# A scan's first level over half the columns, and two instructions moved within its period

**Profile.** One profiled execution on the slowest core, in us unless ns is written; L12 is line 12 of the kernel. 1 busy time (PEld: TensorE's weight loads), 2 busy tenths in 40 slices (PEclk: granted clock), 3 DMA queues, 4 the chain that ended last, 5 costly groups with the idle time before them and its releaser, 6 DMA issues. The chain is left out here.

```text
span 2059.7 us, 54932 instructions
## 1 busy us (share of the span) xinstructions
PE 1880.9 (91%) x23436; PEld 1170.9 (57%) x23436; DVE 1154.1 (56%) x2299; ACT 786.5 (38%) x2059; POOL 589.9 (29%) x733
## 2 busy tenths in 40 slices
PE   6999999999999999999989968888988888888698
PEld 3555655435544544554434357777777777777343
DVE  4534433214584668104244267778877777777674
ACT  3211111114325553222001156556666555665332
POOL 0111111013303332000222145545555554554011
PEclk9999999999999999999999989999999999999899
DMA  8300010640013766744653143454433333333742
GB/s 346 123 21 21 25 38 0 259 181 31 31 34 88 216 175 178 216 143 139 212 166 114 67 118 105 128 140 114 117 90 106 98 103 100 102 104 82 240 153 89
DMA packets 269781, 247.60 MB, mean 120 GB/s; under 512 B 92769, under 2 KB 226145, under 8 KB 266082
## 3 DMA queue, kind: packets, MB, share of 16 engines
q1 hardware_dynamic: 269538, 244.09, 38.7%
HBM read 164.32 MB, written 79.69 MB: 118 GB/s over the span
## 5 line engine op out<-in xcount | busy, mean ns | idle before, releaser
L1019 PE MATMUL ps<-xt,w_slab 128*128 128x512 f32 (+1 forms) x800 | 297.5, 526 | 0.0
L1019 PEld LDWEIGHTS ps<-xt,w_slab 128*128 128x128 f32 x800 | 148.3, 190 | 146.3 <-issue 122.6
L2229 PE MATMUL ps<-XU,TT_second 64*64 64x128 f32 x3840 | 171.7, 282 | 22.0 <-ACT XU L1983 10.0
L1914 POOL TENSOR_TENSOR bk<-feat,growth 128x256 f32<-128x256 f32 x160 | 121.6, 781 | 196.0 <-ACT growth L1967 196.0
L2196 PE MATMUL ps<-ar,bk 64*64 64x192 f32 (+1 forms) x1280 | 132.5, 321 | 31.9 <-DVE XG L2092 14.5
L645 PE MATMUL ps<-h,fgo 128*128 128x512 f32 x320 | 141.8, 598 | 2.4 <-PEq L202 2.4
L2199 PE MATMUL ps<-ar,bk 64*64 64x192 f32 (+1 forms) x1280 | 136.3, 329 | 1.0 <-issue 1.0
L2229 PEld LDWEIGHTS ps<-XU,TT_second 64*64 64x64 f32 x3840 | 114.4, 134 | 37.4 <-DVE TT_second L2111 18.1
L2071 DVE COPY_PREDICATED W<-mask,ps 128x128 f32<-128x128 int32 x320 | 102.2, 319 | 35.7 <-PE ps L2229 23.9
L1560 PE MATMUL ps<-w_last,gated 128*128 128x512 f32 x256 | 113.4, 602 | 1.2 <-DVE gated L1651 1.2
L2111 DVE STREAM_TRANSPOSE TT_second<-W 128x256 f32<-128x256 f32 x240 | 105.6, 440 | 5.6
(11 more groups left out here) (304 smaller groups left out, 4306.2 us busy)
## 6 DMA issues: line engine op xcount, KB each, us to landing
feat<-feature_scratch SPq DMA_DIRECT2D x160, 256.0 KB
feature_scratch<-k_feats SPq DMA_DIRECT2D x64, 320.0 KB, 5.1
feature_scratch<-k_feats SPq DMA_DIRECT2D x24, 640.0 KB, 6.7
k_feats<-in_modw SPq DMA_DIRECT2D x8, 1536.0 KB, 6.7
w_slab<-in_rwin SPq DMA_DIRECT2D x24, 512.0 KB, 6.9
V<-v_token_scratch SPq DMA_DIRECT2D x320, 32.0 KB, 2.6
fgo<-in_modw SPq DMA_DIRECT2D x8, 1024.0 KB, 8.1
fw_slab<-in_fwin SPq DMA_DIRECT2D x16, 512.0 KB, 4.5
```

What stands on the lines that cost most here:

```text
L1019: mm = pe.matmul(ps[:, bank, 0:n], (w1t if i is None else w[:, i % 2])[:, k, :], src[:, k, a:a + n], start=k == 0, stop=k == KT - 1)
L1914: g.tensor_tensor(d4(bk[s][:, :, slot, :]), fe(every, lo, 768), d4(E3[s][:]), ALU.mult).then_inc(op_ready, 1)
L2229: mm = pe.matmul(of_pos(4, b)[to, :, b, :], TT_second[at_, b, :], XU[s][at_, :, b, :], start=True, stop=True)
```

**Old kernel.**

- time, median of 3: 2058.18 us (2055.63 to 2059.86)
- profiled execution: time, span: 2061.55 us, 2059.7 us
- TensorE matmul busy: 1880.9 us (91%)
- VectorE busy: 1154.1 us (56%)
- ScalarE busy: 786.5 us (38%)
- GpSimd busy: 589.9 us (29%)
- first and last running sum of the scan start at: 1188.0 and 1882.6 us
- 1188 to 1900 us: TensorE, VectorE, ScalarE, GpSimd busy: 606.03, 552.58, 427.29, 372.70 us

**Task.**

```python
def step(s, inp):
    r_t, w_t, k_t, v_t, a_t, b_t = inp
    sa = jnp.einsum('bhij,bhj->bhi', s, a_t)
    s = s * w_t[:, :, None, :] + sa[..., None] * b_t[:, :, None, :] + v_t[..., None] * k_t[:, :, None, :]
    return s, jnp.einsum('bhij,bhj->bhi', s, r_t)
```

**Patch.** The first level's masked copy takes only those columns that level 1 can change (every second one), as the later levels do, in place of all 256: the mask shrinks to 128 columns, and the source `AT` gets two columns of padding, so that the same view can be taken of it. On VectorE the two running sums of chunk c+3 move ahead of the level-4 copy and transpose of chunk c+1. On ScalarE `first_n(…, 1)` moves from behind `second_x8` to right behind `sa(…, 0)`.

```diff
-NMASK = 256 + 128 * len(LEVELS)
+NMASK = 128 + 128 * len(LEVELS)
...
-    AT = [sb(f"AT{s}", [P, B4, CK]) for s in two]
+    AT_cols = [sb(f"AT{s}", [P, B4 * CK + 2]) for s in two]
...
+    AT = [blocks(t) for t in AT_cols]
...
                 if Q_:
                     sa(j, c, 0)
+                if A_:
+                    first_n(j, c + 2, 1)
                 if B_:
                     second_x8(j, c + 1)
-                if A_:
-                    first_n(j, c + 2, 1)
                 if Q_ and is_lat(c):
                     y(j, c, 0)
...
             def first_mt1(j, cc):
                 s = par(cc)
                 v.wait_ge(aa, count("act_first", j, cc, AA["at1"]))
-                v.copy_predicated(flat(XU1[:, 0]), mask[:, 0:256], flat(AT[s][:])).then_inc(da, 1)
+                v.copy_predicated(changed(XU1.rearrange("p x b t -> p (x b t)"), 1), runs(mask[:, 0:128], 1), changed(AT_cols[s], 1)).then_inc(da, 1)
...
             def period(j, c, ahead):
                 A_, B_, Q_ = c + 2 >= 0 and (ahead or c + 2 < NCH), c + 1 >= 0 and (ahead or c + 1 < NCH), c >= 0
-                if B_:
-                    second_w(j, c + 1, 4)
-                    second_tt(j, c + 1, 4)
                 if ahead or c + 3 < NCH:
                     cums(j, c + 3)
                 if j == 0 and c == -2:
                     masks()
+                if B_:
+                    second_w(j, c + 1, 4)
+                    second_tt(j, c + 1, 4)
                 if A_:
                     first_x(j, c + 2, 0)
...
-    smask = np.concatenate([np.repeat(tab_levels[0][:, ::-1], 2, axis=1).reshape(P, 256)] + [level_cols(m, k) for m, k in zip(tab_levels[1:], LEVELS)], axis=1)
+    smask = np.concatenate([level_cols(tab_levels[0][:, ::-1], 1)] + [level_cols(m, k) for m, k in zip(tab_levels[1:], LEVELS)], axis=1)
```

More of the change, by code:

```diff
@@ L2069, in masked @@
             def masked(k, bank):
-                lo = 256 + LEVELS.index(k) * 128
+                lo = 128 + LEVELS.index(k) * 128
                 return v.copy_predicated(changed(W_cols[k], k), runs(mask[:, lo:lo + 128], k), pair_changed(bank, 256, k))
```

**Estimate beforehand.** TensorE was taken to work nearly all the time, waiting only for named VectorE or ScalarE products. Costs of 33 us less 20 us of savings gave +13 us, cut to +8 us for slack: 2066 us, range 2040 to 2088.

**Outcome.** New time over old: 1.017, so slower.

The changed kernel takes 2096.01 us (2086.83 to 2099.16, 4 runs) against 2056.9 us of the kernel before on the same chip: ratio 1.017, 95% interval 1.0144 to 1.0196. It is slower by about 39 us. All ratios here are worked out from the single runs and not from the medians, so the two can differ by a thousandth or so.

What follows compares the result with a forecast made beforehand.

Steps and rivals of the forecast that it cites:

- the delay: Running sums ahead of level 4's masked copy on VectorE: XU and TensorE's level 4 about 0.3 us late in 60 periods, 18 us.
- the load waits: Where VectorE's sums wait for feature loads (19 times), level 4 no longer runs inside the wait: about 0.8 us each, 15 us.
- I count 15 us of the 26: First level's copy over 128 columns, ahead of the M1 transpose: 329 ns less over 80 chunks is 26 us, 15 us counted.
- the 5 us for ScalarE's move: Moving G's second half into a stretch where ScalarE idles for the level-8 copy brings the second R copy sooner: 5 us gained.

**Why the prediction was right on the side and wrong on the size.**

**The main cause.** Putting VectorE's running sums ahead of the level-4 copy and transpose makes ScalarE's XU, TensorE's level 4 and what follows late in nearly every period. That edit alone took the kernel from 2056.22 to 2086.46 us; with it undone, the rest of the change took 2056.07 us. In the changed kernel ScalarE waited for level 4's copy ahead of XU in 68 of 79 periods (39.5 us; none before), and TensorE's wait for XU went from 8.6 to 62.2 us. The sums' new place accounts for 30 us of the 39 us. The ratio of the changed kernel (1.0144 to 1.0196) and that of the sums alone (1.0128 to 1.0183) overlap, and their scans took 733.5 and 731.0 us from the first to the last first-level copy, so nothing shows that the other two parts cost anything.

**Right: the delay.** The prediction had level 4's copy 0.70 us later, half of it absorbed by XU's slack, and 0.3 us a period at TensorE, 18 us over the 60 periods without a wait for loads. In the traces the copy moved by 0.82 us and TensorE's level 4 by 0.45 us, taking one period of each. With the collision (below) taken away in both orders, the scan grew by 24.2 us over 79 distances, 0.31 us each; 16.3 us of it fell on the 53 in which the sums waited for no load. The copy moved by more than 0.70 us since the second sum became longer, 557 ns in the median in place of 396. With the sums alone moved, it took 0.56 us or more in the 60 periods in which it overlapped a GpSimd operation and at most 0.40 us in the other 20.

**Too large: the load waits.** The prediction added 15 us, 0.8 us each, for periods in which the sums wait for their features and level 4 can no longer run inside the wait. In the pair of kernels without a collision, the 26 distances with such a wait grew by 8.0 us, again 0.31 us each. So a load wait added nothing to the common delay. For the order the prediction had 33 us in all, and 30 us was measured. That this fits is in part luck: it had too much for the loads and nothing for the collision.

**The step that failed: "I count 15 us of the 26" for the narrower copy.** This credited the first level's copy over 128 columns with 329 ns less in each of 80 chunks and called 15 us of that gained. With the narrower copy as the only change the kernel took 2055.76 us against 2056.22 us: it was worth nothing, and without its 15 us and the 5 us for ScalarE's move the forecast is over 30 us slower. The step failed twice. First, the duration: the prediction took 319 ns from the later levels' copies, a mean over levels. By their timeline rows level 2's copy, which takes columns in runs of two, needs 0.41 to 0.46 us, and those in runs of four and more 0.23 to 0.31 us (kernel before). The new copy takes single columns, and its shortest was 447 ns against 446 ns for the old one over 256 columns. Second, the worth: when the copy was fed from PSUM with a zero mask, at the sums' old place, its mean fell from 639 to 451 ns, TensorE's wait for M1 fell from 12.5 to 2.4 us, and the kernel took 2056.38 us against 2058.27 us, ratio 1.0002 (0.9982 to 1.0023). Where the freed time went is not shown. TensorE's wait for XG stood at 20.8 us (13.7 before), but it stood at 19.1 us too with only ScalarE's move, which frees no such wait. A wait of 12.5 us at one product was no 12.5 us of the path.

**The cost that the prediction lacked: the collision.** The longer copies (600 ns in the median before) were read as the copy's own length. They are copies that wait for a GpSimd operation. In the old order 40 of 80 took over 0.6 us, with the sums first 77. What changed is when the copy is released, counted from the start of GpSimd's two bk operations. With the sums first it was 0.69 to 0.71 us in 57 periods, just as the second operation began, and the copy took 1.01 to 1.03 us, ending 0.31 us behind GpSimd. Before, 32 were released 0.60 to 0.69 us behind the start and went first. What moves the release by these hundredths is not shown. With the data from PSUM and a zero mask, all 80 took 441 to 456 ns with the sums first. Whether the collision costs time is less certain: some 8 us in the new order by the medians of the runs (2078.8 us without it, 2086.46 us with it, intervals that overlap), nothing in the old.

The Trainium skill ("SBUF — State Buffer", section "Who interferes with whom") says that a VectorE instruction with two SBUF inputs contends with a GpSimd instruction that reads SBUF, and that the shared ports are an exclusive lock for whichever issues first. These traces agree: 1.02 us with data and mask in SBUF, 0.45 us with the mask alone there, and a GpSimd pair of 1.70 us in place of 1.42 us where the copy came first. These 0.28 us more are less than the copy's 0.45 us, so the traces don't show that GpSimd waits for the whole of the copy's profiled time.

**The 5 us for ScalarE's move** did not come either: alone it gave a ratio of 0.9992 (0.997 to 1.0014). The instruction fills a gap (ahead of XU for level 8, in which ScalarE waits for level 16's copy, not level 8's), but what it saves is waited again: ahead of the R copies ScalarE now waited for TensorE 83 times of 160, 32.1 us, in place of 23 times, 13.5 us.

The sum was to be +13 us, cut to +8 us for unseen slack. With the copy and ScalarE at zero it would have been +33 us, against the 30 us measured for the order alone and 39 us for the whole change. The side was right because the delay of level 4 was, but the size hung on 20 us of savings that did not exist.

**What to carry to other kernels.**

An instruction that nobody waits for soon should not stand ahead of one whose product two engines pass on, even if it is ready earlier: ask how late the other's consumer becomes, and take its slack off. Here the sums cost 0.3 us a period in 80 periods, 24 us, and the copy of level 4 fed ScalarE and through it TensorE. Before crediting a smaller instruction, compare its shortest duration with that of an instruction of the same access pattern, and see what its longer ones overlap with; a spread from 446 to 1016 ns at one shape is a wait inside the instruction. And a wait for one product is worth counting only if the next product in line would not come just as late; here a wait of 12.5 us was taken away almost wholly, and the time did not change.

**What the hardware showed that was not expected.**

- A masked copy with 128 elements a partition in single columns takes as long as one with 256 contiguous elements (447 and 446 ns at the least); in runs of four or more, 128 elements take 0.23 to 0.31 us, though these have their data in PSUM.
- The narrower copy frees GpSimd sooner all the same. Where the copy went first, released 0.67 us behind the start of GpSimd's pair, the pair took 1.69 us beside the copy over 256 columns and 1.56 us beside that over 128.
- A masked copy with mask and data in SBUF takes up to 1.04 us beside GpSimd's operations; with the data in PSUM and a zero mask none of 160 took more than 0.458 us.
- A running sum (`tensor_tensor_scan`) with both inputs in SBUF took 0.39 to 0.40 us in the 20 periods in which it overlapped no GpSimd operation, and 0.56 us or more in the 60 in which it did (sums alone moved).
- Some hundredths of a microsecond decide who waits: a copy released 0.68 us behind the start of GpSimd's pair, ahead of its second operation, took 0.45 us, and one released 0.71 us behind it, as the second began, took 1.02 us.
